# Mamba2's decay exponentials and first sums kept in accumulators, and the gating of the last eight tiles on GpSimd

## The chip, the cores and the metric

The kernel runs on one core of one Trainium2 chip, as one program for the five engines: TensorE (matmuls into accumulator banks, called pb0 to pb7), VectorE, ScalarE, GpSimd and SyncE, which starts the transfers. The metric is device time in microseconds. Three runs of the kernel before gave 2473.52, 2469.57 and 2472.18 us; the median is 2472.18.

## The reference, cut to what matters

The model is a two-layer hybrid block followed by a second two-layer block; the second layer of the second block has a Mamba2 mixer, on 256 positions. With 32 heads of 64 channels in four groups of eight heads, cut to what is computed:

```
z, xbc, dt = split(rms_norm(h) @ w_in)            # 2048, 3072, 32 columns
x, B, C    = split(silu(conv4(xbc)))              # 2048, 4*128, 4*128
dt         = softplus(dt + dt_bias);  A = -exp(a_log)
cum        = cumsum(dt * A)                       # along the 256 positions, per head
decay      = exp(where(causal, cum[l] - cum[s], -inf))
y          = einsum((C @ B^T per group) * decay, x * dt)   # one chunk of 256
y          = (y + d_skip * x) * silu(z)
y          = y * rsqrt(mean(y*y per group of 512) + eps) * gnorm
h          = h + y @ w_out
```

All is float32. A large matmul is done as three passes: both operands are split into a rounded upper part and the rest.

## The kernel before, in words

**Pieces.** A projection is done in pieces: 1024 rows of the input by 128 columns, 512 KB of weights. For a piece SyncE loads `raw`, ScalarE copies it rounded to `wh` (L359, `a_split`), GpSimd subtracts to get `wl` in four operations of 128x256 (L372, `g_split`), and TensorE runs 24 matmuls (L281). Four buffers of each kind are in rotation, and each engine prepares the piece three ahead. ScalarE's split for a piece waits for the matmuls of the piece four back.

**Lanes.** The order on each engine is that of the program. The same function `walk` is run once for each engine, with a table of what that engine does under a name. A projection is the foreground; it yields four times a piece, after each 6 matmuls. A background generator, here `ssd`, gets a turn for 0.9 of these yields. What an engine has no entry for in its table costs it nothing. So the queues of the engines are written in one common order, and semaphores hold them together. GpSimd's table had only the splits and a few other entries: it did not walk through `ssd`.

**The stage.** In front of the stage stand the first eight z tiles, dt and the eight B and C tiles. Then come 16 pieces of x (kind `xbc`) and the 8 later pieces of z (kind `zg`, tiles 8 to 15), with `ssd` as the background. For an x tile ScalarE makes the first tap of the convolution (`a_x`), VectorE three more (L3660, `v_x`), ScalarE the tanh, and VectorE the product that ends the silu (L3699, `v_late`), one tile late. For a z tile there are a tanh and one product (L3703).

**The background.** `ssd` takes steps t = 0 to 36, each with two halves. Head t has, in this order: `ssd_row` (first half, TensorE): cumulative sums are spread over the partitions by a matmul and the causal mask is added by another, 384 columns into bank 3 or 4 (3 + t % 2); `ssd_exp` (second half, ScalarE): two exponentials with the bias of the column, out of the bank into an SBUF buffer ER, one of four; `ssd_weigh` for head t-1 (second half, VectorE, L3839): ER times CB, the group's C·B product, into MR, one of four. Every second step: `ssd_turn` and `ssd_turned` transpose an x tile; `ssd_values` (second half, TensorE) multiplies two heads' MR with x into bank 5 or 6 (5 + j % 2), for tile j = (t-4)/2; `ssd_y` (first half, VectorE, L3857) makes the first sum of tile j = (t-6)/2, bank plus d_skip times x, into XC; `ssd_gated` (second half, VectorE, L3863) multiplies it with the gated z tile, as soon as that is done; `ssd_square` (ScalarE, L3867) squares it a step later. When tile 7 is squared, `ssd_norm(0, 1)` starts, one part each half-step: `gn_sum` (VectorE, L3900 and L3902), `gn_total` (TensorE, sums over partitions), `gn_ln`, `gn_root` (ScalarE), `gn_scale` (L3927), `gn_hi`, `gn_lo` (L3944). The same for groups 2 and 3 runs behind the output projection `odo`, whose pieces follow on directly.

**Waits around the change.** `ssd_row(t)` waits for exponential t-2, which frees its bank. `ssd_exp(t)` waits for weighing t-4 (its ER buffer). `ssd_values(j)` waits for weighings 2j and 2j+1, for the turned x tile, and for first sum j-2, which frees its bank. ScalarE's tanh and its exponential and logarithm need different tables, so that a table load comes in between.

## Time and profile before

| | us |
|---|---|
| median of three runs | 2472.18 |
| profiled execution | 2473.39 |
| its span, first to last instruction | 2471.6 |
| TensorE busy | 2361.9 (96%) |
| GpSimd busy | 2001.7 (81%) |
| VectorE busy | 1378.1 (56%) |
| ScalarE busy | 1350.9 (55%) |

Busy time is the union of an engine's instructions. A matmul's duration is that of one through the pipeline, while the next one starts some 0.12 us after it; to see how long a sequence takes, subtract start times. The same holds, by less, for VectorE and ScalarE: a successor starts about 0.08 us ahead of the printed end. The mean granted clock of TensorE over the span is 0.99 of 2.4 GHz. The x part of the stage lies from about 2084 to 2141 us, the z part until 2184, and the output projection follows.

### The profile page before, as it was taken

How to read it: one execution, taken by the hardware profiler on the slowest of the kernel's cores; microseconds unless marked ns; L12 is line 12 of the kernel's file. 1: busy time of each engine (PE TensorE's matmuls, PEld its weight loads, DVE VectorE, ACT ScalarE, POOL GpSimd, SP SyncE). 2: the span in 40 equal slices, each digit the busy share in tenths (PEclk: the TensorE clock that was granted, in tenths of full speed). 3: DMA queues.
4: the chain of work that ended last, by engine and by line, in shares of the span. 5: the costliest groups of instructions: out<-in, count | busy, mean ns of one | idle time of the engine just before them, and what ended most of it. 6: DMA issues, size and time to landing. Idle time of an engine off the chain costs nothing.

```text
span 2471.6 us, 51044 instructions
## 1 busy us (share of the span) xinstructions
PE 2361.9 (96%) x20054; PEld 2269.2 (92%) x20054; DVE 1378.1 (56%) x2481; ACT 1350.9 (55%) x2347; POOL 2001.7 (81%) x2171
## 2 busy tenths in 40 slices
PE   9999999999999999999999998889899998898999
PEld 8989999999999889999999998787899998798999
DVE  7784432457726865433458646644545447864550
ACT  5545555556645545556457646552554546656553
POOL 8987668899989977679899988350579997586997
PEclk9999999999999999999999999999999999999999
DMA  7554544456655554445456765130246665343665
GB/s 210 148 148 117 147 126 143 126 163 179 181 170 163 143 142 135 123 137 151 137 165 194 222 187 133 56 106 8 69 140 193 190 178 137 94 137 103 188 191 159
DMA packets 692381, 360.77 MB, mean 146 GB/s; under 512 B 13776, under 2 KB 689968, under 8 KB 692144
## 3 DMA queue, kind: packets, MB, share of 16 engines
q1 hardware_dynamic: 689168, 350.15, 49.5%
q10 hardware_dynamic: 2976, 7.36, 1.0%
q8 instruction: 161, 2.64, 0.4%
q14 instruction: 76, 0.62, 0.1%
HBM read 349.72 MB, written 1.05 MB: 142 GB/s over the span
## 4 chain that ended last, share of the span: by engine, by line
PE 69%; DVE 13%; POOL 8%; ACT 5%; issue 3%; DMA 2%; SPq 0%; ACTq 0%; DVEq 0%; POOLq 0%
PE pb L281 68%; POOL wl L372 8%; ACT wh L359 1%; ACT pool L309 1%; DVE bx L3660 1%; DVE pool L3839 1%; DMA raw<-in_w_in 1%; DVE u2l L680 1%; PE pb L584 1%; DVE pool L1177 0%; DVE pool L1176 0%; DVE pool L3699 0%; ACT bx L309 0%; DMA raw<-in_ffn_w 0%; DVE pool L643 0%
## 5 line engine op out<-in xcount | busy, mean ns | idle before, releaser
L372 POOL TENSOR_TENSOR wl<-raw,wh 128x256 fp32r<-128x256 f32 (+1 forms) x2164 | 1995.9, 954 | 457.2 <-ACT wh L359 436.9
L359 ACT ACTIVATE wh<-raw 128x1024 fp32r<-128x1024 f32 (+2 forms) x669 | 690.5, 1034 | 456.9 <-PE pb L281 233.2
L281 PE MATMUL pb<-xh,wh 128*128 128x272 f32 (+2 forms) x3104 | 926.9, 299 | 13.5 <-POOL wl L372 2.9
L281 PE MATMUL pb<-xl,wh 128*128 128x272 f32 (+2 forms) x3104 | 889.3, 287 | 0.0
L281 PE MATMUL pb<-xh,wl 128*128 128x272 f32 (+2 forms) x3104 | 889.2, 286 | 0.0
L281 PEld LDWEIGHTS pb<-xh,wh 128*128 128x128 f32 x3104 | 590.8, 190 | 34.2 <-POOL wl L372 9.6
L281 PEld LDWEIGHTS pb<-xl,wh 128*128 128x128 f32 x3104 | 591.1, 190 | 2.2
L281 PEld LDWEIGHTS pb<-xh,wl 128*128 128x128 f32 x3104 | 590.5, 190 | 0.0
L281 PE MATMUL pb<-pool 64*64 64x64 f32 (+9 forms) x2944 | 224.8, 254 | 40.7 <-DVE pool L1190 8.2
L281 PE MATMUL pb<-u2h,wh 128*128 128x256 f32 x840 | 239.1, 285 | 3.4 <-DVE u2l L680 3.4
L281 PEld LDWEIGHTS pb<-pool 64*64 64x64 f32 (+4 forms) x2944 | 168.4, 144 | 75.4 <-DVE pool L1190 10.4
L281 PE MATMUL pb<-u2l,wh 128*128 128x256 f32 x840 | 234.5, 279 | 0.0
L281 PE MATMUL pb<-u2h,wl 128*128 128x256 f32 x840 | 234.5, 279 | 0.0
L281 PE MATMUL pb<-hidh,wl 128*128 128x256 f32 (+1 forms) x704 | 200.0, 284 | 0.0
L281 PE MATMUL pb<-hidl,wh 128*128 128x256 f32 (+1 forms) x704 | 199.2, 283 | 0.0
L281 PE MATMUL pb<-hidh,wh 128*128 128x256 f32 (+1 forms) x704 | 199.1, 283 | 0.0
L309 ACT ACTIVATE pool<-pool 128x256 f32<-128x256 f32 (+8 forms) x167 | 118.4, 713 | 124.9 <-DVE pool L2084 56.3
L708 DVE TENSOR_TENSOR h<-h,pb 128x256 f32<-128x256 f32 (+1 forms) x80 | 34.0, 427 | 252.6 <-PE pb L281 252.4
L281 PEld LDWEIGHTS pb<-u2h,wh 128*128 128x128 f32 x840 | 157.9, 188 | 5.2 <-DVE u2l L680 4.4
L281 PEld LDWEIGHTS pb<-u2l,wh 128*128 128x128 f32 x840 | 157.9, 188 | 0.5
L281 PEld LDWEIGHTS pb<-u2h,wl 128*128 128x128 f32 x840 | 157.9, 188 | 0.0
L281 PE MATMUL pb<-dor,wh 128*128 128x272 f32 (+1 forms) x512 | 151.2, 295 | 3.0 <-DVE rgr L680 1.9
(428 smaller groups left out, 3640.1 us busy)
## 6 DMA issues: line engine op xcount, KB each, us to landing
raw<-in_w_in SPq DMA_DIRECT2D x208, 512.0 KB, 3.8
raw<-in_ffn_w SPq DMA_DIRECT2D x120, 512.0 KB, 4.0
raw<-in_w_ffn_in SPq DMA_DIRECT2D x88, 512.0 KB, 3.8
raw<-in_w_branch SPq DMA_DIRECT2D x48, 512.0 KB, 4.1
raw<-in_od_w_in SPq DMA_DIRECT2D x41, 512.0 KB, 3.8
raw<-in_w_ffn_out SPq DMA_DIRECT2D x32, 512.0 KB, 4.2
raw<-in_ev_w_in SPq DMA_DIRECT2D x20, 512.0 KB, 3.9
raw<-in_w_out SPq DMA_DIRECT2D x16, 512.0 KB, 4.1
```

What stands on the lines that cost most here:

```text
L281: return e.matmul(out, lhsT=l, rhs=r, start=a, stop=z, skip_group_check=True)
L309: return E.e.activation(o, i, f, bias=bias, scale=scale)
L359: E.e.activation(hi, src, ACT.Copy).then_inc(*sig("weight_hi", ("hi", g)))
L372: E.e.tensor_tensor(lo[:, s, :], src[:, s, :], hi[:, s, :].bitcast(F32), SUB).then_inc(*sig("weight_lo", *[("lo", g, i) for i in ks]))
L584: m = E.e.transpose(banks[r % 3][0:tn, i * P:(i + 1) * P], TB[:, j % 2, t0:t0 + tn], ident)
L680: e.scalar_tensor_tensor(out=lo[:, k, 0:n], in0=src[:, k, :], scalar=gain(gname, k), in1=hi[:, k, 0:n].bitcast(F32), op0=MLT, op1=SUB).the ...
L708: E.e.tensor_tensor(x, x, banks[place(p, j, r)][:, 0:p.n], ADD).then_inc(*sig("residual", ("out", r), ("h", E.nid, j)))
L3660: m = e.scalar_tensor_tensor(out=c[:, q:NS], in0=o[:, 0:NS - q], scalar=vc("scw", 4 * j + 3 - q), in1=c[:, q:NS], op0=MLT, op1=ADD)
L3839: e.tensor_tensor(m_, x, CB[:, g, :], MLT).then_inc(*sig("weigh", ("mr", hh)))
```

## The change

The exponentials are written back into banks 3 and 4, from which they come, and ER is gone. The weighing reads the bank. `ssd_row(t)` therefore waits for weighing t-2, and `ssd_exp` for no weighing. `ssd_weigh(t-1)` moves from the second half of step t to its first half, ahead of the first sum. The first sums of tiles 0 to 7 stay in banks 5 and 6, and VectorE's gating reads them there and writes XC; `ssd_values(j)` waits for gating j-2 as long as j < 10, and for the first sum j-2 after that. The gating of tiles 8 to 15 is done by GpSimd, which for this walks through `ssd` too. It has no other entry there, and waits for the first sum and the z tile.

```diff
     def ssd(E):
...
                 E.do("ssd_row", t)
+            if 1 <= t < 33:
+                E.do("ssd_weigh", t - 1)
             if t % 2 == 0 and 6 <= t < 37:
                 E.do("ssd_y", (t - 6) // 2)
...
-            if 1 <= t < 33:
-                E.do("ssd_weigh", t - 1)
...
     def pe_ssd_row(E, hh):
         e, B = E.e, banks[3 + hh % 2]
         if hh >= 2:
-            e.wait_ge(*at("er", hh - 2))
+            e.wait_ge(*at("mr", hh - 2))
...
     def a_ssd_exp(E, hh):
-        e, B, x = E.e, banks[3 + hh % 2], ER[hh % 4]
+        e, B = E.e, banks[3 + hh % 2]
         e.wait_ge(*at("row", hh))
-        if hh >= 4:
-            e.wait_ge(*at("mr", hh - 4))
-        else:
+        if hh == 0:
             e.wait_ge(*at("dtt"))
-        act(E, x[:, 0:NS], B[:, 0:NS], ACT.Exp, bias=CUT[:, 0, hh:hh + 1])
-        act(E, x[:, NS:384], B[:, NS:384], ACT.Exp, ...)
+        act(E, B[:, 0:NS], B[:, 0:NS], ACT.Exp, bias=CUT[:, 0, hh:hh + 1])
+        act(E, B[:, NS:384], B[:, NS:384], ACT.Exp, ...)

     def v_ssd_weigh(E, hh):
-        e, x, m_, g = E.e, ER[hh % 4], MR[hh % 4], hh // 8
+        e, x, m_, g = E.e, banks[3 + hh % 2][:, 0:384], MR[hh % 4], hh // 8
...
     def pe_ssd_values(E, j):
         if j >= 2:
-            e.wait_ge(*at("ssd_y", j - 2))
+            e.wait_ge(*at(*(("gz", j - 2) if j < 10 else ("ssd_y", j - 2))))
...
     def v_ssd_y(E, j):
         E.e.wait_ge(*at("val", 2 * j + 1))
-        E.e.scalar_tensor_tensor(out=XC[:, j, :], in0=XC[:, j, :], ..., in1=banks[5 + j % 2][:, 0:NS],
+        B = banks[5 + j % 2][:, 0:NS]
+        E.e.scalar_tensor_tensor(out=B if j < 8 else XC[:, j, :], in0=XC[:, j, :], ..., in1=B,
...
+    def g_ssd_gated(E, j):
+        if j >= 8:
+            E.e.wait_ge(*at("ssd_y", j))
+            E.e.wait_ge(*at("z", j))
+            E.e.tensor_tensor(XC[:, j, :], XC[:, j, :], Z[:, j, :], MLT).then_inc(*sig("gz", ("gz", j)))

     def v_ssd_gated(E, j):
-        E.e.wait_ge(*last("ssd_y"))
-        E.e.wait_ge(*at(*(("z_first", j // 2) if j < 8 else ("z", j))))
-        E.e.tensor_tensor(XC[:, j, :], XC[:, j, :], Z[:, j, :], MLT).then_inc(*sig("gz", ("gz", j)))
+        if j >= 8:
+            return
+        E.e.wait_ge(*last("ssd_v"))
+        E.e.wait_ge(*at("z_first", j // 2))
+        E.e.tensor_tensor(XC[:, j, :], banks[5 + j % 2][:, 0:NS], Z[:, j, :], MLT).then_inc(*sig("ssd_v", ("gz", j)))
```

## Rows read from the trace of the kernel before

**Rows 1.** By stretch: length, busy of PE, PEld, DVE, ACT, POOL; clock; DMA.
```profile
2094.00:2141.00 47.00, 43.29 (x349) 38.85 (x350) 45.82 (x79) 31.64 (x74) 34.28 (x40) 1.00 0.41 113
2141.00:2156.00 15.00, 9.53 (x55) 7.86 (x56) 9.48 (x20) 7.20 (x14) 4.86 (x7) 0.77 0.26 71
2156.00:2184.00 28.00, 26.80 (x223) 23.93 (x222) 22.63 (x39) 21.54 (x47) 21.92 (x24) 1.00 0.33 95
```
**Rows 2.** Line, engine, operation, shapes, xcount | busy us, mean ns | idle; VectorE.
```profile
L3839 DVE TENSOR_TENSOR pool<-pool 128x384 f32<-128x384 f32 x32 | 28.2, 881 | 0.0
L3863 DVE TENSOR_TENSOR pool<-pool 128x256 f32<-128x256 f32 x16 | 13.5, 846 | 0.2
```
**Rows 3.** The one line L3839: shortest, median, longest in ns.
```profile
L3839 DVE TENSOR_TENSOR pool<-pool x32: 541/1052/1097, 2089.2 to 2177.4; 128x384 f32<-128x384 f32 x32
```
**Rows 4.** Groups by shape, whole kernel, an addition out of an accumulator.
```profile
L708 DVE TENSOR_TENSOR h<-h,pb 128x256 f32<-128x256 f32 x48 | 20.0, 420 | 141.0 <-PE pb L281 141.0
```
**Rows 5.** Group of GpSimd's splits, 2200 to 2220.
```profile
L372 POOL TENSOR_TENSOR wl<-raw,wh 128x256 fp32r<-128x256 f32 x29 | 21.2, 768 | 0.0
```
**Rows 6.** Timeline (start us, us, what xcount [idle before <-releaser]), GpSimd, z part.
```profile
2167.22 18.78 POOL L372 TENSOR_TENSOR wl<-raw,wh 128x256 fp32r<-128x256 f32 x20 [2.45 <-ACT wh L359]
2188.31 6.32 POOL L372 TENSOR_TENSOR wl<-raw,wh 128x256 fp32r<-128x256 f32 x8 [2.31 <-ACT wh L359]
```
**Rows 7.** Timeline of VectorE, one x piece.
```profile
2132.05 1.50 DVE L3660 SCALAR_TENSOR_TENSOR bx<-pb,vec,bx 128x255 f32<-128x255 f32 x3
2133.47 0.41 DVE L3699 SCALAR_TENSOR_TENSOR pool<-tb,bx 128x256 f32<-128x256 f32 x1
2133.81 1.09 DVE L3839 TENSOR_TENSOR pool<-pool 128x384 f32<-128x384 f32 x1
2134.82 0.47 DVE L3857 SCALAR_TENSOR_TENSOR pool<-pool,vec,pb 128x256 f32<-128x256 f32 x1
2135.21 0.70 DVE L3839 TENSOR_TENSOR pool<-pool 128x384 f32<-128x384 f32 x1
2135.84 0.95 DVE L3863 TENSOR_TENSOR pool<-pool 128x256 f32<-128x256 f32 x1
2136.71 0.47 DVE L3660 SCALAR_TENSOR_TENSOR bx<-pb,vec,bx 128x255 f32<-128x255 f32 x1
```
**Rows 8.** Timeline of TensorE: values, first of 18 projection matmuls, the turn behind them.
```profile
2131.75 0.87 PE L281 MATMUL pb<-pool 128*64 128x256 f32 x8
...
2133.66 0.28 PE L281 MATMUL pb<-xh,wh 128*128 128x256 f32 x1
...
2135.77 0.38 PE L3793 MATMUL pb<-idone,pool 128*128 128x128 f32 x2
```
**Rows 9.** Timeline of TensorE, instructions ahead of which it was idle.
```profile
2098.00 0.41 PE L3793 MATMUL pb<-idone,pool 128*128 128x128 f32 x2 [0.73 <-DVE pool L3799]
...
2140.93 0.41 PE L3793 MATMUL pb<-idone,pool 128*128 128x128 f32 x2 [0.36 <-DVE pool L3799]
2145.94 1.22 PE L281 MATMUL pb<-pool,cst 128*128 128x256 f32 x2 [4.31 <-DVE pool L3902]
...
2165.81 0.41 PE L3793 MATMUL pb<-idone,pool 128*128 128x128 f32 x2 [1.20 <-ACT pool L3804]
2187.06 0.70 PE L281 MATMUL pb<-pool,cst 128*128 128x256 f32 x2 [2.02 <-DVE pool L3902]
```
**Rows 10.** Busy time by stretch: two with a low granted clock.
```profile
2145.90:2151.00 5.10, 5.06 (x23) 3.94 (x24) 1.88 (x4) 1.76 (x2) 0.00 (x0) 0.54 0.30 89
2188.00:2191.50 3.50, 3.50 (x17) 3.32 (x17) 0.07 (x1) 2.07 (x5) 3.15 (x5) 0.52 0.35 105
```
**Rows 11.** Groups by line and shape, ScalarE, in the stage.
```profile
L309 ACT ACTIVATE pool<-pb,pbuf 128x256 f32<-128x256 f32 x32 | 15.0, 468 | 0.0
...
L309 ACT ACTIVATE bx<-pb,vec 128x256 f32<-128x256 f32 x12 | 6.7, 560 | 8.2 <-DVE pool L3699 6.4 <-PE pb L281 1.6
```
**Rows 12.** The chain that ended last: start, us, what; behind the last z piece.
```profile
2184.94 0.47 DVE pool L3863
```

More of the change, by code:

```diff
@@ L3520, in program @@
     MR = [pv(16512 + 384 * i, [384]) for i in range(4)]
-    ER = [pv(18048 + 384 * i, [384]) for i in range(4)]
     def v_dt(E, p, j, r, g):
@@ L3715, in program @@
     V_EVAC["zg"], A_EVAC["zg"], PE_EVAC["zg"] = v_zg, a_zg, pe_zg
+    G_EVAC["xbc"], G_EVAC["zg"] = pe_x, pe_zg
     def ssd(E):
@@ L3856, in v_ssd_y @@
         E.e.wait_ge(*at("val", 2 * j + 1))
[L3857 to L3863 removed]
+        B = banks[5 + j % 2][:, 0:NS]
+        E.e.scalar_tensor_tensor(out=B if j < 8 else XC[:, j, :], in0=XC[:, j, :], scalar=vc("sd", j), in1=B,
+                                 op0=MLT, op1=ADD).then_inc(*sig("ssd_v", ("ssd_y", j)))
+    def g_ssd_gated(E, j):
[3 more added lines that the diff above has]
+            E.e.tensor_tensor(XC[:, j, :], XC[:, j, :], Z[:, j, :], MLT).then_inc(*sig("gz", ("gz", j)))
+    def v_ssd_gated(E, j):
+        if j >= 8:
[3 more added lines that the diff above has]
+        E.e.tensor_tensor(XC[:, j, :], banks[5 + j % 2][:, 0:NS], Z[:, j, :], MLT).then_inc(*sig("ssd_v", ("gz", j)))
     def a_ssd_square(E, j):
@@ L4133, in program @@
           "gn_ln": a_gn_ln, "gn_root": a_gn_root, "gn_hi": a_gn_hi}
-    GP = {"project": g_project, "begin": g_begin, "prime": g_prime, "rw_main": g_rw_main}
+    GP = {"ssd": ssd, "ssd_steps": ssd_steps, "late": pe_late, "ssd_gated": g_ssd_gated, "project": g_project, "begin": g_begin, "prime": g_prime, "rw_main": g_rw_main}
     walk(Lane("plan", Counting(), PLAN))
```

4 lines of the change are left out of this document (1 added, 3 removed).

## The prediction

> **What bounds the kernel now.** I read first the busy time by stretch for the Mamba2 stage [rows 1]. While the x projection runs (2094 to 2141) VectorE is busy for 45.8 of 47 us and TensorE for 43.3; GpSimd (34.3) and ScalarE (31.6) have room. From 2141 to 2156 TensorE is busy for only 9.5 of 15 us, at a granted clock of 0.77 on average. From 2156 to 2184 it is busy for 26.8 of 28. Everything outside this stage is untouched, and the end of the kernel follows this stage in series, so a microsecond that TensorE gains here should be a microsecond of the span.
>
> The groups by line and shape [rows 2] say why VectorE is full: 32 weighings (L3839, SBUF times SBUF) take 881 ns each and 16 gatings (L3863) 846 ns. The spread of one line is telling: 541 ns at least, 1052 in the median [rows 3]. So about half of a typical weighing is something other than its own work. The group of an addition of 128x256 with one input in an accumulator stands at 420 ns [rows 4], against 846 for a gating of the same size. GpSimd shows the other side: its 128x256 subtraction has a mean of 768 ns where VectorE has little to do [rows 5], and 18.78/20 = 939 ns in the z part [rows 6].
>
> Next, one x piece in VectorE's own order [rows 7]. By start times: three taps 1.42, the late silu product 0.34, weighing 1.01, first sum 0.39, weighing 0.63, gating 0.87; 4.66 us to the next taps. Over the x part, where GpSimd's 40 operations are ten pieces, VectorE has 45.8/10 = 4.6 us of work a piece, TensorE 4.3, ScalarE 3.2 [rows 1]. VectorE is the slowest, but by 0.3 us a piece only. From TensorE's timeline [rows 8] come the parts: 18 projection matmuls start within 2135.77 - 2133.66 = 2.11, so one takes 0.117 and a block of six 0.70; a row (384 and 256 columns against 256) 0.29; the values of a tile 0.80 (0.87 less the overlap).
>
> Last, where TensorE really waits [rows 9]: six waits for VectorE between 2098 and 2141 (first and last shown), 3.70 us together; one of 4.31 at 2145.94 for the first group total; about 1.2 more ahead of the second total, since 5.47 of the 15 us to 2156 are idle [rows 1]; 1.20 at 2165.81, for a ScalarE eviction; 2.02 at 2187.06. Two stretches behind such waits run at or near the lower clock level [rows 10]: 0.54 of 2.4 GHz for 5.1 us and 0.52 for 3.5 us, which costs 0.46 x 5.1 = 2.3 and 0.48 x 3.5 = 1.7 us.
>
> **The change part by part.**
>
> *Exponentials in the accumulator.* ScalarE still makes 32 pairs, the larger at 468 ns [rows 11], now written where they were read. No row shows a ScalarE write to an accumulator. From above it is bounded by the dearest eviction of this size, 560 (with two operands per partition), from below by as much the other way, 376. I take 468, so no change; 0.09 either way, twice a head, is +-0.3 us a piece, and ScalarE has 1.1 us to spare.
>
> *Weighing from the accumulator.* No row has 128x384 from there. From below 420 ns [rows 4], from above 1052 [rows 3]. I take 550, by the undisturbed weighing of 541: 881 - 550 = 0.33, times 32 = 10.6 us off VectorE.
>
> Two rules of the Trainium skill bear on this. SBUF — State Buffer, "Who interferes with whom", says that a VectorE instruction with two SBUF inputs competes with a GpSimd instruction that reads SBUF and one with a single such input does not; by it the whole excess over 541 goes in all 32, which is what I take, while a cause other than GpSimd would leave 1052 in the median and the sum at nothing. VectorE: DVE Perf Modes, the section on the TRN2 errata, speaks against the change: it gives an accumulator source 62 cycles more of fixed cost than an SBUF source, 65 ns, which would take 2.1 of the 10.6 us back. The rows show no such surcharge: the addition from the accumulator takes 420 ns for 256 columns, and the undisturbed weighing, both inputs in SBUF, 541 for 384; at one cycle a column, 133 ns for 128, the fixed parts are the same within 12 ns.
>
> *First sums j<8 stay in the accumulator, gating reads them there.* The sum's write to an accumulator is in no row; between 0.42, the addition out of one [rows 4], and 0.56, ScalarE's dearest [rows 11], I leave it at 0.47: 8 times 0.1 at most. The gating goes from 846 to 420 eight times: 3.4 us. Their banks are held until the gating, but values(j) asks for gating j-2, which VectorE reaches two half-steps after the sum and two before values(j): free, as long as VectorE keeps up.
>
> *Gating j>=8 to GpSimd.* 6.8 us leave VectorE. GpSimd gets eight operations of 770 to 940 ns, 6.2 to 7.5 us, in its FIFO between splits of weight pieces. GpSimd had idle times of 2.45 and 2.31 us around the last five splits [rows 6]. With VectorE's two-SBUF operations mostly gone, a piece's split falls from 18.78/5 = 3.76 to 4 x 0.768 = 3.1 [rows 5, 6]; with 0.77 for a gating that is 3.85 a piece, against 26.8/7 = 3.8 for TensorE there [rows 1]. So the splits hold out. Behind a waiting gating stand the splits, for which TensorE waits only after three prepared pieces: some 4 us of slack.
>
> *The new wait.* Row(t) now waits for weighing t-2 instead of exponential t-2, since bank 3 or 4 is occupied until then. That is not free. In the old trace TensorE is well ahead: it opens step 20 with the turn at 2135.77 [rows 8], when VectorE has just finished the weighing of head 17, begun at 2135.21; that of head 18, for which row(20) would wait now, stands behind the next taps, at 2138.9 or later [rows 7], 3 to 4 us later than the row. Now TensorE can be ahead by one step at most. Moving the weighing ahead to the first half of a step helps it. The loop at a piece's end: matmul ends, 0.2 until ScalarE's copy, 0.56 [rows 11], less its overlap 0.1, taps 1.42, late product 0.34 to 0.85, weighing 0.5, together 2.9 to 3.4. If the piece ended in front of a row, TensorE reaches the row that needs this weighing after a row and two blocks, 1.8 us (odd step), or with turn and values 2.8 (even step); about half of the pieces do. Cost: 0.2 to 1.2 us for five or six pieces, plus some 2.5 us at the start, where four z products of 128x512, each dearer than a gating, stand between the first weighings. I followed the twelve pieces: TensorE is 2.3 us late at piece 7, level at piece 11, and at the end of x15 about 0.8 us ahead of the old trace. A VectorE piece of 3.8 instead of 4.8 us does that; the old waits of 3.70 go, new ones of about 2.9 come.
>
> *The first group total.* The last x piece ended two blocks, a row and a wait ahead of the turn at 2140.93: 2140.93 - 1.40 - 0.29 - 0.36 = 2138.9. The total starts 7.1 us later, because VectorE is that far behind [rows 9]. Now: ScalarE, with 3.2 us of work a piece, has square 7 ready after about 2.8; VectorE does taps, late product and weighing 20 by 3.1 and the group's sum (512 and 256 columns, 0.66 + 0.42 undisturbed) by 4.2. That is 2.9 us sooner. The wait falls from 4.31 to about 1, and with it the fall of the clock, 2.3 us [rows 10]. Of it I count 1.5: behind total(0) a chain of ln, table load, two tanh, and now one weighing more ahead of the turned copy decides when total(1) starts.
>
> *The z part* had only 1.20 of wait, for ScalarE, which remains: 0, between -0.5 and +1.5 (the tighter row wait while VectorE has the norm's scalings to do).
>
> *The end.* The old chain after the last z piece is tanh, product, first sum 0.39 [rows 7], gating 0.47 [rows 12], the sums for group 2, total(2). VectorE now goes from sum to group 2 at once: total(2) 0.5 to 1 us sooner. But gating 15 waits on GpSimd behind split z15 and gating 14: about 2.5 us after the last matmul instead of 1.8, then square, table load, split, ln: total(3) about where it was. Together -0.3, from -1.8 (clock stays up) to +1.5.
>
> Sum: -0.8 - 2.9 - 1.5 + 0 - 0.3 = -5.5. Of the profiled execution, 2473.4 (span 2471.6 and 1.8 around it), that makes 2467.9; it lies 1.2 above the median of the runs, so 2466.7.
>
> **The rivals.**
>
> 1. *VectorE's relief is eaten by the row wait.* If a weighing takes 0.7 rather than 0.55, or each hop costs 0.1 more, every piece ends in a stall; the x part comes out 2 to 3 us longer than I reckon and only the group total gains: 2469.5 to 2472. For it: the 3 to 4 us by which row(20) would have had to wait. Against it: VectorE gets 1 us a piece.
>
> 2. *Slower: lock-step.* TensorE can't run ahead, so VectorE, never idle in the old x part, now waits for each piece's matmuls, while ScalarE's queue (the exponential behind tap copy, tanh and split) stretches the loop row, exponential, weighing, row beyond two steps, 4.6 us. At 0.8 us a piece over the old 4.66 for 12 pieces, minus the 4.4 of the total: +5, 2477. It decides once the loop takes 5.4 us; I add up 0.3 for the row, at most a piece's 3.2 on ScalarE [rows 1], 0.55 and 0.3 for hops: 4.35.
>
> 3. *More than I think.* The six waits go entirely, the z part loses its 1.2, and the clock stays at its upper level throughout (1.7 us at 2188 [rows 10]): 2461 to 2463.
>
> 4. *GpSimd in the way*: each gating holds the splits and TensorE enters the output projection short of weights, where GpSimd is busy without a pause [rows 5]. It gives back 2 to 4 us: 2469 to 2471. The 2.31 of idle time at 2188 speaks against it.
>
> **How the numbers follow.** Forecast (2464 to 2469.5) 0.55; rival 1 and 4 together 0.22; rival 2 0.11; rival 3 0.12. A change of 0.2%, 4.9 us, is about what a measurement of this kernel can tell from none: below 2467.2 is faster. Of the forecast's own range six parts in ten lie below it (0.33), with rival 3 0.45; same is 0.22 + 0.22 = 0.44; slower 0.11. Range for 8 in 10: 2462 to 2474.5.
>
> **What would show it.** Weighing at 0.5 to 0.6 us, gating j<8 at 0.42; VectorE's share of the x part from 97% to about 80%; TensorE's waits there with the weighing as releaser; the 4.31 down to 1 to 2, and no stretch at 0.54 behind it; eight gatings on GpSimd, with no wait of TensorE for a split. I am wrong if rows stall in nearly every step, or the first total is not over 4 us earlier.

## The result, and the profile after

The changed kernel is not faster, and in its first set of runs it is slower by little. Its median is 2479.36 us over 16 runs (2475.73 to 2493.33) against 2472.68 for the kernel before (16 runs, 2467.98 to 2481.0) on the same chip; the ratio is 1.0032, 95% interval 1.0020 to 1.0045. A second set of 12 runs of the changed kernel on another occasion (e19) gave 1.0010 (0.9988 to 1.0032), which taken alone doesn't tell it from the kernel before; the two medians of that set, 2476.94 and 2478.35, would by themselves give 0.9994. Both intervals leave out the forecast gain of 5.5 us (a ratio of 0.9978), and they overlap between 1.0020 and 1.0032, a loss of 5 to 8 us.

The prices of single instructions came out. The first fence has groups by line and shape of the changed kernel between 2080 and 2215 us (line, engine, shapes, count | busy us, mean ns | idle before), the second the one line of the weighing with its shortest, median and longest.

```profile
L372 POOL TENSOR_TENSOR wl<-raw,wh 128x256 fp32r<-128x256 f32 x108 | 83.5, 806 | 46.3 <-ACT wh L359 46.3
...
L3837 DVE TENSOR_TENSOR pool<-pb,pool 128x384 f32<-128x384 f32 x32 | 17.4, 549 | 8.1 <-ACT pb L309 4.9 <-PE pb L281 3.2
L309 ACT ACTIVATE pb<-pb,pbuf 128x256 f32<-128x256 f32 x32 | 14.2, 444 | 6.4 <-PE pb L281 6.4
...
L3863 POOL TENSOR_TENSOR pool<-pool 128x256 f32<-128x256 f32 x8 | 5.9, 753 | 1.0 <-DVE pool L3702 1.0
L3856 DVE SCALAR_TENSOR_TENSOR pb<-pool,vec,pb 128x256 f32<-128x256 f32 x8 | 3.8, 477 | 0.0
...
L3870 DVE TENSOR_TENSOR pool<-pb,pool 128x256 f32<-128x256 f32 x8 | 3.3, 415 | 0.1
```

```profile
L3837 DVE TENSOR_TENSOR pool<-pb,pool x32: 540/546/559, 2102.1 to 2192.4; 128x384 f32<-128x384 f32 x32
```

The weighing (now L3837) went from 881 to 549 ns and has no spread left (541 to 1097 in [rows 3], 540 to 559 here). The gating out of the accumulator takes 415 instead of 846 ns, the first sum into one 477, the larger exponential 444 instead of 468, a gating on GpSimd 753.

Next, busy time by stretch (columns as in [rows 1]), three stretches of the kernel before and four of the changed one. The last three are cut at the same matmuls in both: total(0) to total(1), total(1) to the first matmul of the output projection, and from there to total(3).

```profile
2145.90:2155.20 9.30, 8.13 (x46) 6.75 (x46) 3.89 (x10) 5.30 (x8) 1.02 (x2) 0.75 0.16 49
2155.20:2183.50 28.30, 27.06 (x221) 24.17 (x222) 23.43 (x40) 21.22 (x45) 22.22 (x24) 1.00 0.32 94
2183.50:2189.80 6.30, 4.28 (x29) 4.03 (x28) 3.87 (x7) 3.81 (x6) 3.98 (x7) 0.87 0.56 167
```

```profile
2108.00:2155.00 47.00, 44.37 (x358) 39.38 (x357) 36.15 (x78) 30.71 (x73) 28.77 (x40) 1.00 0.41 113
...
2159.90:2169.80 9.90, 7.79 (x46) 6.33 (x46) 4.13 (x10) 5.27 (x8) 2.58 (x5) 0.83 0.21 55
2169.80:2200.10 30.30, 28.65 (x220) 25.22 (x221) 16.50 (x32) 19.93 (x44) 20.19 (x27) 0.94 0.30 88
2200.10:2209.30 9.20, 4.50 (x29) 3.99 (x27) 3.39 (x6) 5.24 (x10) 5.52 (x8) 0.77 0.39 114
```

VectorE is busy for 36.2 of 47 us in the x part, not 45.8 [rows 1]. But the same work of TensorE takes longer in each later stretch: 9.9 for 9.3 us, 30.3 for 28.3, 9.2 for 6.3, and the clock that was granted is 1.00 in none of them. The second trace of the same kernel (e19) has 8.45, 32.25 and 7.70 us there, at 1.00, 0.89 and 1.00. So where the clock falls, and the 9.9, differ between executions of one kernel; the longer second and third stretch do not.

What TensorE waits for (us in total, times, longest), and ahead of which instructions it was idle (timeline; rows, then totals):

```profile
PE pb L281 <- DVE pool L3837: 7.3, 7, 1.6
PE pb L281 <- ACT rs L309: 2.4, 1, 2.4
PE pb L281 <- DVE pool L3909: 2.3, 1, 2.3
PE pb L281 <- issue: 1.8, 1, 1.8
PE pb L281 <- ACT pool L3804: 1.2, 1, 1.2
```

```profile
2106.15 0.44 PE L281 MATMUL pb<-cumr,selr 128*128 128x384 f32 x1 [1.29 <-DVE pool L3837]
2109.55 0.44 PE L281 MATMUL pb<-cumr,selr 128*128 128x384 f32 x1 [1.20 <-DVE pool L3837]
2116.00 0.44 PE L281 MATMUL pb<-cumr,selr 128*128 128x384 f32 x1 [0.84 <-DVE pool L3837]
...
2134.42 0.44 PE L281 MATMUL pb<-cumr,selr 128*128 128x384 f32 x1 [0.55 <-DVE pool L3837]
...
2158.17 0.44 PE L281 MATMUL pb<-cumr,selr 128*128 128x384 f32 x1 [1.52 <-DVE pool L3837]
2159.92 0.67 PE L281 MATMUL pb<-pool,cst 128*128 128x256 f32 x2 [1.19 <-ACT pool L3804]
...
2169.88 0.67 PE L281 MATMUL pb<-pool,cst 128*128 128x256 f32 x2 [1.82 <-issue]
...
2204.03 0.70 PE L281 MATMUL pb<-pool,cst 128*128 128x256 f32 x2 [2.34 <-DVE pool L3909]
...
2209.27 1.19 PE L281 MATMUL pb<-pool,cst 128*128 128x256 f32 x2 [2.35 <-ACT rs L309]
```

The old waits for the turned copy [rows 9] are gone; in their place stand waits of rows (`pb<-cumr,selr`) for a weighing, ahead of rows 3, 4, 6, 13 and 22. The wait ahead of total(0), at 2159.92, fell from 4.31 to 1.19, and still total(0) starts hardly sooner, since row 22 ahead of it is late. VectorE around that row (timeline):

```profile
2155.34 1.52 DVE L3659 SCALAR_TENSOR_TENSOR bx<-pb,vec,bx 128x255 f32<-128x255 f32 x3 [0.50 <-ACT bx L309]
2156.78 0.87 DVE L3698 SCALAR_TENSOR_TENSOR pool<-tb,bx 128x256 f32<-128x256 f32 x1
2157.57 0.55 DVE L3837 TENSOR_TENSOR pool<-pb,pool 128x384 f32<-128x384 f32 x1
2158.04 0.74 DVE L3907 TENSOR_TENSOR pool<-pool 128x512 f32<-128x512 f32 x1
2158.81 0.83 DVE L3909 TENSOR_TENSOR pool<-pool 128x256 f32<-128x256 f32 x1
```

Weighing 20 (2157.57) stands behind the taps and the late product of x15, and these behind ScalarE's first tap. The row starts 0.05 us after the weighing's end. The last two lines are the sum for the first group.

The end of the stage, GpSimd and then ScalarE (timelines):

```profile
2196.15 2.81 POOL L372 TENSOR_TENSOR wl<-raw,wh 128x256 fp32r<-128x256 f32 x4 [1.75 <-ACT wh L359]
2198.92 1.44 POOL L3863 TENSOR_TENSOR pool<-pool 128x256 f32<-128x256 f32 x2
2201.14 3.42 POOL L372 TENSOR_TENSOR wl<-raw,wh 128x256 fp32r<-128x256 f32 x4 [0.78 <-ACT wh L359]
2204.52 1.43 POOL L3863 TENSOR_TENSOR pool<-pool 128x256 f32<-128x256 f32 x2
```

```profile
2199.70 0.42 ACT L3874 ACTIVATE pool<-pool 128x256 f32<-128x256 f32 x1 [2.82 <-POOL pool L3863]
2200.02 1.04 ACT L359 ACTIVATE wh<-raw 128x1024 fp32r<-128x1024 f32 x1
...
2205.29 0.42 ACT L3874 ACTIVATE pool<-pool 128x256 f32<-128x256 f32 x1 [3.65 <-POOL pool L3863]
2205.98 0.42 ACT L3874 ACTIVATE pool<-pool 128x256 f32<-128x256 f32 x1 [0.28 <-POOL pool L3863]
2206.42 1.28 ACT L301 ACT_TABLE_LOAD   x1
...
2208.67 0.46 ACT L309 ACTIVATE rs<-pb,sm 128x256 f32<-128x256 f32 x1
```

This is a ring. ScalarE idles 2.82 us ahead of a square (L3874) for a gating on GpSimd. The gating stands behind GpSimd's split, the split waits 1.75 us for ScalarE's rounded copy, and ScalarE's next rounded copy (2200.02) stands behind the square; GpSimd's splits at 2201.14 can only start when it is done. The last two gatings wait behind these four splits, the last square comes at 2205.98, and the table load, the rounded copy and the logarithm (`rs<-pb`, 2208.67), which frees the accumulator for total(3), come after it.

**Where the time went.** Start times on TensorE's timeline cut the stage at the same matmuls in every kernel, counted in us from the first turn. "Low" is the sum over the three stretches behind total(0) of length times (1 - granted clock); it bounds from above what the slower clock cost. In the kernels with later totals a block of six matmuls and the eight matmuls of the values, 1.5 us together, stand ahead of total(0) instead of behind it, so that their way to total(0) has 1.5 us more of work and the next column as much less.

| kernel, one execution each | row 22 | total(0) | total(0) to first output matmul | from there to total(3) | in all | low |
|---|---|---|---|---|---|---|
| before | 57.33 | 62.17 | 37.53 | 6.26 | 105.96 | 3.1 |
| changed | 59.74 | 61.49 | 40.20 | 9.15 | 110.84 | 5.6 |
| changed, second trace (e19) | 59.17 | 60.92 | 40.70 | 7.70 | 109.32 | 3.6 |
| e1 gating back on VectorE | 59.71 | 61.46 | 39.94 | 5.22 | 106.62 | 3.5 |
| e2 changed, squares of j>=8 later | 59.16 | 60.91 | 40.85 | 6.07 | 107.83 | 3.6 |
| e4 before + gating on GpSimd | 57.33 | 62.18 | 39.30 | 11.19 | 112.67 | 3.9 |
| e5 before + exponentials, weighing early | 59.62 | 61.36 | 40.98 | 5.22 | 107.56 | 3.4 |
| e6 first sums, weighing early | 56.08 | 60.38 | 42.64 | 5.22 | 108.24 | 4.7 |
| e7 e1, weighing late | 74.55 | 76.30 | 39.89 | 5.22 | 121.41 | 1.7 |
| e8 before + the wait, weighing early | 65.22 | 67.22 | 44.66 | 5.22 | 117.10 | 6.8 |
| e10 e1, turned copy first | 59.70 | 61.23 | 40.94 | 5.22 | 107.39 | 3.6 |
| e12 e1, totals 0, 1 later | 59.64 | 61.64 | 37.77 | 5.22 | 104.63 | 1.8 |
| e13 first sums alone | 54.77 | 59.35 | 36.95 | 6.01 | 102.31 | 2.3 |
| e14 e13, totals 0, 1 later | 54.80 | 59.39 | 35.08 | 5.52 | 99.99 | 3.1 |
| e15 before, totals 0, 1 later | 56.84 | 61.70 | 33.07 | 5.54 | 100.31 | 0.0 |
| e16 e13, all totals later | 54.34 | 58.93 | 33.83 | 5.53 | 98.29 | 1.7 |
| e17 e14 + gating on GpSimd, squares later | 54.79 | 59.38 | 35.16 | 7.84 | 102.38 | 1.7 |

Against the kernel before, the changed one is 0.7 us sooner at total(0), loses 2.7 up to the output projection and 2.9 from there to total(3): +4.9. In the second trace it is 1.3 sooner, and loses 3.2 and 1.4: +3.4. Two traces of one kernel differ by 1.5 us, so smaller differences between single ones say little. Two columns repeat well, though: row 22 comes between 59.2 and 59.7 in all seven traces that have the exponentials in the accumulator and the weighing early, and the way from the first output matmul to total(3) takes 5.22 in all seven (e1, e5 to e8, e10, e12) that have every gating on VectorE and one of these two things or both. From total(3) to the end every one of these executions takes 280.4 to 282.2 us. The first trace of the changed kernel is of the slowest of its 16 runs (2493.33), and was 14.7 us late before the stage began (first turn at 2098.4 against 2083.8); the second (2475.39) began it at 2083.2. The other kernels begin it between 2080 and 2100, whatever they change: that part is scatter between executions, not the change.

### The profile page after: what moved, and what is told of

It is laid out like the page before. It is cut to its first block, busy times and chain, and to the rows that moved or that the text cites. A ratio compares the mean times of both kernels' runs of the same rounds, so it can differ in the third digit from the quotient of the medians.

```text
span 2491.5 us, 51013 instructions
## 1 busy us (share of the span) xinstructions
PE 2368.5 (95%) x20054; PEld 2273.9 (91%) x20054; DVE 1376.5 (55%) x2473; ACT 1351.8 (54%) x2347; POOL 1993.2 (80%) x2179
## 3 DMA queue, kind: packets, MB, share of 16 engines
HBM read 349.72 MB, written 1.05 MB: 141 GB/s over the span
## 4 chain that ended last, share of the span: by engine, by line
PE 65%; POOL 12%; DVE 12%; ACT 5%; issue 4%; DMA 2%; SPq 0%; ACTq 0%; DVEq 0%; POOLq 0%
PE pb L281 63%; POOL wl L372 12%; ACT wh L359 1%; ACT pool L309 1%; DVE bx L3659 1%; DVE pool L1177 1%; DVE pool L1176 1%; DMA raw<-in_w_in 1%; PE pb L584 1%; ACT bx L309 1%; DMA raw<-in_ffn_w 0%; DVE pool L643 0%; DVE bx L690 0%; DVE pool L1042 0%; DVE pool L1200 0%
```

## The experiments

Ratios are to the kernel before, from 12 runs each (6 of e7, 11 of e8), with their 95% interval. Ratios can be compared across the experiments, medians can't: the kernel before had a median of 2472.38 us in the set of e1 to e5, 2476.16 in that of e6 to e10, 2476.56 in that of e12 to e15 and 2478.35 in that of e16 to e19. Of the changed parts, "exponentials" means exponentials in the accumulator with row(t) waiting for weighing t-2, "first sums" the sums and gatings of tiles 0 to 7 in the accumulator.

**e1: the changed kernel with all gatings on VectorE.**

```diff
     def v_ssd_gated(E, j):
         if j >= 8:
-            return
+            E.e.wait_ge(*at("z", j))
+            E.e.tensor_tensor(XC[:, j, :], XC[:, j, :], Z[:, j, :], MLT)...
+            return
```

> The changed kernel with the gating of tiles 8 to 15 on VectorE again (SBUF times SBUF, about 0.85 us each); exponentials and first sums stay in accumulators. Theory RING (ScalarE's square waits for GpSimd's gating, which stands behind a split, which waits for ScalarE's rounding, which stands behind the square): the 10.8 us of ScalarE waits for L3863 on GpSimd go, the third and fourth group totals move from 3.9 and 9.2 us after the first output-projection matmul back to about 3.4 and 6.2, and the kernel is 3 to 4 us faster than the changed one: 2475 to 2476 where before is 2472.7. Theory LOCK-STEP (the row's wait for the weighing carries the whole loss): not more than 1 us changes, 2478 to 2480.

2475.53 us, ratio 1.0006 (0.9990 to 1.0022); stage 106.62, 4.2 us less than the changed kernel and 2.7 less than in its second trace. Nearly all of it lies behind the first output matmul: 5.22 us to total(3) instead of 9.15 and 7.70. Total(2) comes 3.00 us behind that matmul, 0.6 sooner than before (3.59), although VectorE has all its gatings again; the changed kernel has 3.91 and 3.14 there. The x part is that of the changed kernel to 0.03 us, so GpSimd has no part in the loss there.

**e2: the changed kernel with the squares of tiles 8 to 15 three steps behind their gating instead of one.**

```diff
-                squares.append(ungated.pop(0))
-                E.do("ssd_gated", squares[0])
+                j = ungated.pop(0)
+                squares.append((j, t + (1 if j < 8 else 3)))
+                E.do("ssd_gated", j)
```

> The changed kernel with the gating left on GpSimd, but the squares of tiles 8 to 15 on ScalarE three steps behind their gating instead of one. The same work on the same engines. RING: the order alone was at fault; GpSimd gets its roundings in time, the last gating ends within 3 us of the last z piece instead of 5.8, and the kernel is 2 to 4 us faster than the changed one (2475 to 2477). Rival (GpSimd's eight gatings cost their own time, 8 x 0.74 us, in front of the splits): at most 1 us is won, 2478 to 2480.

2476.19 us, ratio 1.0008 (0.9990 to 1.0026); from the first output matmul to total(3) 6.07 us, against 9.15 and 7.70. Only ScalarE's order differs, so this is what the ring cost: 1.6 to 3.1 us of the 2.5 to 3.9 by which the changed kernel is behind e1 there. The smaller numbers compare traces whose clock was 1.00 in this stretch; the 9.15 fell in one with 0.77. The last gating ends 2.7 us behind the first output matmul, where it ended 5.8 and 4.4 behind it.

**e4: the kernel before with only the gating of tiles 8 to 15 on GpSimd.**

```diff
     def v_ssd_gated(E, j):
+        if j >= 8:
+            return
...
-    GP = {"project": g_project, ...
+    GP = {"ssd": ssd, "ssd_steps": ssd_steps, "late": pe_late, "ssd_gated": g_ssd_gated, "project": g_project, ...
```

> The kernel before with one part alone: gating of tiles 8 to 15 on GpSimd; exponentials and sums as before. RING: slower than before by 3 to 4 us (2476), the loss at the totals behind the last z piece, with ScalarE waiting for GpSimd's gating for about 10 us. LOCK-STEP: within 1 us of before, since VectorE's 6.8 us are off a full engine and rows are free to run ahead.

2483.14 us, ratio 1.0035 (1.0016 to 1.0055): this part alone costs no less than the whole change. Up to total(1) the stage is that of the kernel before to 0.2 us, behind it 1.8 and 4.9 us are lost. Its waits, ScalarE's squares for GpSimd and TensorE's totals for VectorE:

```profile
ACT pool L3876 <- POOL pool L3865: 14.4, 5, 4.4
PEld pb L281 <- DVE pool L3911: 9.2, 2, 4.6
PE pb L281 <- DVE pool L3911: 8.7, 2, 4.4
```

ScalarE stands still for 14.4 us in five squares, and total(2) waits 4.4 instead of 2.0. The splits were not the trouble: TensorE waits for none in the stage.

**e5: the kernel before with the exponentials and the earlier weighing.**

```diff
-            e.wait_ge(*at("er", hh - 2))
+            e.wait_ge(*at("mr", hh - 2))
...
-        act(E, x[:, 0:NS], B[:, 0:NS], ACT.Exp, ...
+        act(E, B[:, 0:NS], B[:, 0:NS], ACT.Exp, ...
```

> The kernel before with one part alone: exponentials stay in their banks, rows wait for the weighing, weighing in the first half of a step. VectorE is relieved by 32 x 0.33 us. LOCK-STEP: slower than before by 3 to 5 us (2475.5 to 2478), waits of 0.5 to 1.5 us in front of rows 3, 4, 6 and 22, 5 us or more in all up to the first group total. RING alone: not slower than before, since neither queue is tied to the other; perhaps 1 us faster.

2477.75 us, ratio 1.0015 (0.9997 to 1.0032); stage 107.56, 1.6 us over before. Row 22 comes at 59.62, as in the changed kernel (59.74): this part alone makes that x part, although it takes 10.6 us off VectorE (32 weighings at 550 ns instead of 881).

**e6: first sums alone, and the earlier weighing, with the exponentials in SBUF.** It is e1 with ER put back.

```diff
-            e.wait_ge(*at("mr", hh - 2))
+            e.wait_ge(*at("er", hh - 2))
...
-        act(E, B[:, 0:NS], B[:, 0:NS], ACT.Exp, ...
+        act(E, x[:, 0:NS], B[:, 0:NS], ACT.Exp, ...
```

> The changed kernel with exponentials in SBUF again (rows wait for the exponential) and the gating of tiles 8 to 15 on VectorE again; what is left of the change is that first sums 0 to 7 stay in banks 5 and 6, gated there, and the weighing in the first half of a step. VectorE saves 8 x 0.42 = 3.4 us and no engine gets a tighter wait that matters. LOCK-STEP: rows run ahead again, TensorE's waits for VectorE in the x part shrink from 3.7 us to 1 to 2 and the first total comes 1 to 3 us earlier than in the kernel before: 2469 to 2471. Rival (TensorE's own work is the bound there, whatever VectorE does): within 0.5 us of before in the stage.

2474.71 us, ratio 0.9996 (0.9980 to 1.0013); stage 108.24. Without the row wait row 22 is at 56.08, 3.6 us sooner than in e1. But from total(0) to the output projection it takes 42.64 us, the longest of the kernels whose rows aren't tied, with a wait of 2.16 ahead of total(1). e13 tells where that comes from.

**e7: e1 with the weighing back in the second half of the step.**

```diff
-            if 1 <= t < 33:
-                E.do("ssd_weigh", t - 1)
             if t % 2 == 0 and 6 <= t < 37:
...
+            if 1 <= t < 33:
+                E.do("ssd_weigh", t - 1)
```

> Exponentials and first sums in accumulators, gating on VectorE, and the weighing back in the second half of its step, as in the kernel before. LOCK-STEP: the row's loop gets longer by what VectorE has in a half step, the waits in front of rows grow from 5.4 us up to row 22 to 8 us or more, and the kernel is 2 to 5 us slower than with the weighing in the first half (2478 to 2481). Rival (the position means nothing, the loop is bound by the taps): within 1 us of 2475.5.

2490.03 us, ratio 1.0054 (1.0033 to 1.0075); stage 121.41, 14.8 over e1. What TensorE waits for:

```profile
PE pb L281 <- DVE pool L3837: 21.1, 16, 2.1
```

Sixteen rows wait instead of seven. This is the lock-step that rival 2 described; the changed kernel escapes most of it by the move of the weighing.

**e8: the kernel before with the new wait and the earlier weighing alone; exponentials and sums in SBUF.**

```diff
-            e.wait_ge(*at("er", hh - 2))
+            e.wait_ge(*at("mr", hh - 2))
```

> The kernel before, with exponentials in SBUF, where only row(t)'s wait is the new one (for weighing t-2) and the weighing stands in the first half of a step: the price of the wait without the relief. LOCK-STEP: VectorE stays full at 4.6 us a piece plus the waits for each piece's matmuls that it never had, so 5 to 10 us slower than before in the stage up to the first total (2477 to 2483). Rival (the wait is harmless, writing the exponentials to an accumulator is what costs): within 1 us of before.

2484.16 us, ratio 1.0039 (1.0022 to 1.0056); stage 117.10, 11.1 over before.

```profile
PE pb L281 <- DVE pool L3839: 11.1, 10, 2.6
```

e5 differs from it only in where the exponentials lie, and is 9.5 us shorter. So the relief from the accumulator gives 9.5 us back, where the wait together with the earlier weighing costs 11.1. How the 11.1 divides is not shown, for no run has the earlier weighing alone; up to total(0) it is 5.1. Of either number some 3.5 us can be the clock (low 6.8 here, 3.1 before, 3.4 in e5).

**e10: e1 with the turned copy ahead of the exponential in ScalarE's step.**

```diff
+                if t % 2 == 0:
+                    E.do("ssd_turned", t // 2)
                 E.do("ssd_exp", t)
-                if t % 2 == 0:
-                    E.do("ssd_turned", t // 2)
```

> Exponentials and first sums in accumulators, gating on VectorE, and ScalarE's and VectorE's eviction of the turned x tile ahead of the exponential of its step instead of behind it. The first total waits for the eviction of turn 11, which stands behind exponential 22, and that behind the late row 22. If this chain sets the total: the wait of 1.19 us in front of the first total falls to below 0.5, the total comes 0.7 us earlier, and the lower clock behind it may go (up to 2 us more): 2473 to 2475. Rival (VectorE's group sum sets it anyway): no change in the first total.

2477.42 us, ratio 1.0007 (0.9990 to 1.0025). Ahead of total(0) the wait for the turned tile goes, and one of 0.97 us for VectorE's group sum stands there instead of 1.19: that eviction held total(0) up by 0.2 us only, and neither the 0.7 us nor the 2473 to 2475 that I expected came. The group sum stands behind weighing 20 in VectorE's order, and that is what row 22 waits for, too.

**e12: e1 with totals 0 and 1 half a step later on TensorE.**

```diff
         E.do("gn_sum", gb)
-        E.do("gn_total", ga)
+        if ga:
+            E.do("gn_total", ga)
         yield
+        if not ga:
+            E.do("gn_total", ga)
         E.do("gn_ln", ga)
```

and the same for `gb`.

> Exponentials and first sums in accumulators, gating on VectorE, and the totals of groups 0 and 1 on TensorE half a step later (behind the values of the step instead of right behind turn and row), with their logarithms where they were. In the changed kernel the two totals are followed by stretches at the lower clock level. Theory CLOCK (the z part lost 2 us because waits of 1.2 and 1.8 us in front of the totals are each followed by a slow stretch): both waits fall under 0.5 us, the z part (first total to first output-projection matmul) goes from 39.9 back to 36 to 37.5, and the kernel is at 2471 to 2473. Rival (the z part lost time to the row's wait): the z part stays over 39 us.

2480.00 us, ratio 1.0009 (0.9992 to 1.0026); stage 104.63, 2.0 under e1. The waits ahead of the totals go (under 0.25 for total(0), 0.32 for total(1)), and one of 1.43 for a row and one of 1.05 for a turn come. The z part takes 37.77, but 1.5 us of its 2.2 less is work that now stands ahead of total(0). In its runs the gain doesn't show: the interval is that of e1.

**e13: first sums alone, weighing in the second half as before.** It is e6 with the weighing moved back, as in e7.

> The kernel before with the first sums of tiles 0 to 7 in banks 5 and 6 and their gating there, and nothing else: weighing in its old place, exponentials in SBUF, gating 8 to 15 on VectorE. The run with the weighing in the first half had its first total 1.8 us earlier than before and lost 5 us in the z part. If that loss comes from the weighing's place (it stands ahead of the turned tile for which the second total waits): x part 1 to 2 us shorter than before, z part as before within 0.7 us, kernel 2470 to 2472. Rival (it comes from the sums themselves): z part again 2 us or more longer.

2470.49 us, ratio 0.9986 (0.9969 to 1.0003); stage 102.31, 3.65 under before. Against before, VectorE loses only the 3.4 us of the eight gatings, and yet row 22 comes 2.6 us sooner and total(0) 2.8 sooner, better than the whole change: the waits of the x part go from 3.70 to 1.94. Against e6, which has the same instructions on every engine, it is 5.9 us shorter, 5.7 of them between total(0) and the output projection. So the earlier weighing costs that here, up to 2.4 us of it through the clock (low 4.7 against 2.3). The wait ahead of total(1) is 1.16 here and 2.16 there. The trace names no releaser for it ("issue"), but in both kernels total(1) starts 0.1 us after VectorE's copy of the turned tile ends (L3800, 2150.11 here, 2154.62 there), and in e6 that copy stands behind one more weighing, which itself waits 0.74 us for its exponential. New in e6 is, too, a wait of 1.89 for a turned copy, 89 us behind the first turn. With the weighing early, total(1) waited 1.82 to 2.16 us in every kernel whose totals were not moved; with it late, 1.17 at most.

**e14: e13 with totals 0 and 1 half a step later (diff of e12).**

> First sums 0 to 7 in accumulators alone, and the totals of groups 0 and 1 half a step later. A candidate to beat the kernel before. CLOCK: the wait of 4.3 us in front of the first total falls to about 2.5 and may no longer be followed by a slow stretch; 3 to 5 us less than before: 2468 to 2470. Rival (TensorE meets the same late VectorE in the next row or turn): 0 to 2 us less.

2469.76 us, ratio 0.9970 (0.9953 to 0.9986): faster than the kernel before by 0.3%, where neither set of the changed kernel was. Stage 99.99. The wait fell to 2.53 as expected, but the slow stretch behind it stayed (0.63 over 8.5 us). That the later totals add to what e13 has is not shown by the runs: the intervals of e13 and e14 overlap by far.

**e15: the kernel before with totals 0 and 1 half a step later, and nothing else.**

> The kernel before with the totals of groups 0 and 1 half a step later and nothing of the change. CLOCK: the waits in front of the totals fall from 4.3 and 1.2 us to about 3 and 0.3, 1 to 3 us less than before (2470 to 2472). Rival: what the totals no longer wait for, the next turn waits for; within 0.5 us of before in the stage.

2474.13 us, ratio 0.9991 (0.9969 to 1.0012). Stage 100.31, 5.7 under before. Its two stretches behind total(0):

```profile
2156.50:2163.10 6.60, 5.86 (x47) 5.32 (x47) 3.90 (x10) 5.85 (x11) 1.10 (x2) 1.00 0.21 61
2163.10:2189.60 26.50, 25.36 (x207) 22.90 (x208) 23.37 (x40) 20.56 (x44) 22.18 (x24) 1.00 0.35 100
```

The first had 9.30 us at a clock of 0.75 for the same 46 or 47 matmuls, now 6.60 at 1.00; the wait ahead of total(1) is 0.4 shorter, the rest goes with the clock. The second has 14 matmuls less, the 1.5 us that now stand ahead of total(0). So up to 3.1 of the 5.7 us go with a clock that this one execution had (low 0.0 for 3.1), and the ratio shows no gain that is clear of noise.

**e16: e13 with all four totals half a step later.**

```diff
         E.do("gn_sum", gb)
-        E.do("gn_total", ga)
         yield
+        E.do("gn_total", ga)
         E.do("gn_ln", ga)
```

> e13 (first sums in accumulators, exponentials in SBUF and weighing in the second half as before, gating on VectorE) with each of the four group totals one half-step later on TensorE (the previous kernel of this kind moved only totals 0 and 1). If the wait of 2 us before total 2 and the slow stretch behind it are TensorE asking too early: that wait falls below 1.3 us and the stage from the first turn ends 1 to 2 us below e14, at 98 to 99, ratio 0.996. Rival: the late total pushes ln, table load and scaling of group 2 out, which set the end here: stage 100 to 102, ratio 0.997 to 0.999.

2469.06 us, ratio 0.9969 (0.9954 to 0.9985), that of e14. Stage 98.29, 1.7 under e14. The wait ahead of total(2) is 1.32 instead of 2.02, about what I gave for it; but the totals 2 and 3 come at the same distance from the first output matmul (5.53 for 5.52), since a block of six is only done ahead of the wait. The 1.7 us are elsewhere: 0.5 ahead of total(0), and 1.25 in the stretch behind it, where the clock was 0.63 in e14 and 0.77 here. The cause that I had named for them is not shown.

**e17: e14 with the gating of tiles 8 to 15 on GpSimd and their squares three steps behind (diffs of e4 and e2).**

> e13 with the gating of tiles 8 to 15 on GpSimd, their squares on ScalarE three half-steps later, and totals 0 and 1 a half-step later: GpSimd gating without the row wait and with the ring square-gating-split-rounding loosened. If the GpSimd gating costs only through that ring and through late totals: TensorE never waits for a split and the stage is within 2 us of e14 (98 to 102), ratio 0.996 to 0.999. If GpSimd is in itself the wrong place for these products (0.74 us against 0.47, and behind splits in its order): stage 103 or more, ratio 0.998 to 1.001, with total 3 over 4 us after total 2 as in the changed kernel.

2473.69 us, ratio 0.9982 (0.9967 to 0.9997); stage 102.38, between the two expectations. At the first output matmul it is level with e14 to 0.1 us, but by chance: it has 1.2 us more of waits in the z part (1.70 and 0.62 ahead of turns, for 1.14), and got that back behind total(0), where the clock was 0.77 instead of 0.63. Behind the output matmul total(3) comes at 7.84 instead of 5.52. GpSimd and ScalarE at the end:

```profile
2177.73 3.25 POOL L372 TENSOR_TENSOR wl<-raw,wh 128x256 fp32r<-128x256 f32 x4
2180.94 1.60 POOL L3867 TENSOR_TENSOR pool<-pool 128x256 f32<-128x256 f32 x2
```

```profile
2181.88 0.42 ACT L3878 ACTIVATE pool<-pool 128x256 f32<-128x256 f32 x1 [2.65 <-POOL pool L3867]
```

No ring is left: from 2169.47 on GpSimd has no wait for a rounded copy up to its last gating. Still the last two gatings stand behind four splits (3.25 us) in GpSimd's order, with the squares, the table load and total(3) behind them. So the place itself costs 2.3 us at the end and the ring comes on top; a row wait has no part in either.

**e19: the changed kernel again.**

> The changed kernel once more, unaltered. If its loss is all in the Mamba2 stage: the stage from its first turn again takes 110.8 +-1 us, the ratio is 1.002 to 1.0035, and a profiled execution that is later at the stage's start than the kernel before (2098 against 2084) does not recur by rule: the start lies anywhere from 2080 to 2100, as in the other kernels. If part of the loss lies ahead of the stage (other code in the engines' streams): the start is again at 2095 or later, and the ratio above 1.004.

2476.94 us, ratio 1.0010 (0.9988 to 1.0032); first turn at 2083.2, stage 109.32. The stage lies 0.5 us under the range that I gave, the ratio under its 1.002 to 1.0035, and the start is that of the kernel before (2083.8): no part of the loss lies ahead of the stage.

## Why the prediction was wrong

The forecast was -5.5 us; one set of runs says +0.32%, the other +0.10%, the two traces of the stage +4.9 and +3.4. Two terms of the sum failed first of all: the new wait of the rows (-0.8, measured +2.4 and +1.8 at row 22) and the end (-0.3, measured +2.9 and +1.4). Step by step:

- **Prices of the instructions: right.** Weighing 549 ns (forecast 550), gating j<8 415 (420), first sum into the accumulator 477 (470), the larger exponential 444 (468, bound 376 to 560), GpSimd's gating 753 (770 to 940, so a little under). For the weighing I had rested on the rule of the Trainium skill that a VectorE instruction with two SBUF inputs competes with GpSimd's reads of SBUF and one with a single such input doesn't (SBUF — State Buffer, "Who interferes with whom"). The trace agrees: with one input in the accumulator the longest of 32 is 559 ns, where it was 1097, and GpSimd's splits between 2080 and 2215 us fell as well, from a mean of 888 ns to 806. The surcharge of 62 cycles for an accumulator source that the Trainium skill lists (VectorE: DVE Perf Modes, the section on the TRN2 errata) isn't there: the shortest weighing is 540 ns from the accumulator and was 541 from SBUF.

- **VectorE's relief: right in size, wrong in worth.** Its share of the x part fell from 97% to 36.2/47 = 77% (forecast about 80%). The relief was worth 9.5 us (e8 against e5), but all of it went into the new wait, none into the time. VectorE now idles behind ScalarE's first tap, ScalarE behind TensorE (views of waits, the x and z part together):

```profile
ACT bx L309 <- PE pb L281: 16.0, 12, 2.6
DVE bx L3659 <- ACT bx L309: 13.5, 11, 3.2
```

- **The row wait (-0.8 for the x part): the step that failed first.** I followed the pieces and had new waits of 2.9 us and TensorE 0.8 us ahead at the end. The waits are 5.40 (1.29, 1.20 and 0.84 at rows 3, 4 and 6; 0.55 at 13; 1.52 at 22), 4.88 in the second trace, instead of 2.9. The start took 3.3 and 2.8 of them, for 2.5. At row 21, right behind the last matmul of x15, TensorE is 1.2 us behind the kernel before (0.6 in the second trace) and not 0.8 ahead, and row 22 adds 1.2 more. What I had missed there: row 22 waits for weighing 20 behind the taps and the late product of the last x tile. I had followed the pieces to the end of x15 and not to that row, though row 21, two blocks and a turn come to 0.29 + 1.40 + 0.17 = 1.9 us by my own parts, against a loop of 2.9 to 3.4. e5 gives these waits without the rest of the change, e8 what they and the earlier weighing cost without the relief, 11.1 us. Rival 2 had this mechanism and its sign; its lock-step in every piece is e7's. Rival 1 had the eaten relief at the right place, but with a gain left over.

- **The first group total (-2.9): wait right, gain too large.** The wait fell to 1.19 ("about 1"). From row 21 to total(0) it takes 5.4 us instead of 7.2, so 1.9 of the 2.9 came; I had 4.2 us for that way. On VectorE the late product took 0.87 and the group's sum 0.74 + 0.83, where I had 0.34 to 0.85 and 0.66 + 0.42. The rest was lost ahead of it, in the row waits: total(0) comes 0.7 us sooner (1.3 in the second trace) instead of 3.7.

- **The clock behind it (-1.5): no gain came.** Low clock took at most 3.1 us before, and 5.6 and 3.6 in the two traces after. In the first, a wait of 1.2 instead of 4.3 didn't keep the clock up: it is 0.54 from 2160.4 to 2164.0, and falls again behind total(1) and total(2). In the second it is 1.00 at the same place, behind the same two waits (1.52 and 1.19), and falls to 0.59 later, from 2166 to 2170 in the z part. The fence has two stretches of the first trace, then one of e19:

```profile
2160.40:2164.00 3.60, 3.60 (x19) 2.64 (x18) 1.13 (x3) 1.76 (x2) 0.00 (x0) 0.54 0.56 150
...
2205.00:2214.00 9.00, 6.65 (x30) 6.20 (x29) 3.80 (x6) 6.20 (x10) 6.11 (x9) 0.50 0.29 84
...
2144.60:2148.20 3.60, 3.60 (x32) 3.13 (x31) 1.16 (x3) 2.70 (x3) 0.00 (x0) 1.00 0.55 152
```

- **The z part (0, -0.5 to +1.5):** the waits there and ahead of total(1) sum to 0.35 + 1.82 + 1.57 = 3.74 for 1.17 + 1.20 = 2.37 before, +1.4, at the end of my range; all in all total(0) to the output projection takes 2.7 us more, and 3.2 in the second trace. The move of the weighing, which I had counted as help only, has a hand in it: e6 against e13 loses 5.7 us here, and the wait ahead of total(1) is longer in every kernel that has it, as long as the totals stand where they stood. How much of the changed kernel's 2.7 is due to it and how much to the clock is open.

- **The end (-0.3): the other step that failed.** It missed by 3.2 us in the first trace, as much as the row wait, and by 1.7 in the second. I let gating 15 end 2.5 us behind the last z matmul; it ends at 2204.52 + 1.43 = 2205.95, 5.8 behind the first output matmul at 2200.1 (4.4 in the second trace), and total(3) is 2.9 us later instead of about where it was. Total(2), forecast 0.5 to 1 us sooner, comes 0.3 later in the first trace and 0.5 sooner in the second. I had asked only whether TensorE would wait for a split (rival 4), and it never does in the stage. I did not follow the queue the other way round, from gating to square to ScalarE's rounded copy to GpSimd's split and back to the next gating. e2 opens that ring and gets 1.6 to 3.1 us back, e1 takes the gating away from GpSimd and gets 2.5 to 3.9; in e17, without a ring, GpSimd's order still costs 2.3.

What is open: e12 and e15 gain 2.0 and 5.7 us in their one trace of the stage, and their ratios, 1.0009 and 0.9991, show less than that or nothing; single traces scatter by more than a microsecond. The parts of the loss are read from traces: the ratios of e1, e2 and e5 (1.0006 to 1.0015) overlap with both intervals of the changed kernel. Whether e16 is better than e14 can't be told either. The gain of the first sums with later totals over the kernel before (0.9970 and 0.9969) is shown by both kernels that have them without further changes.

## What to carry to other kernels

A result left in the accumulator made the reader cheaper here (881 to 549 ns) but held the bank until it was read. If TensorE was ahead of that reader, it pays with its own lead, and the relief has to be larger than that price; here it was 9.5 us of relief against 11.1 for the wait and the move that softened it. Take the part of such a change that ties nothing new; here eight gatings alone made the stage 3.65 us shorter in their trace (ratio 0.9986, 0.9969 to 1.0003), and the whole change made it longer. Follow a new wait past the end of the stretch that it was worked out for, to the first point where the engine has no other work. Before work goes to another engine, follow its result round through every in-order queue until it comes back to the same engine, and ask where in that engine's order the last one stands. Asking for a result that TensorE waits for half a step later shortened that wait (4.31 to 2.80 in e15, 1.19 to under 0.25 in e12); that it makes the kernel faster by itself is not shown.

## What the hardware showed that was not expected

The granted clock fell behind short waits too: to 0.54 after two waits of 1.52 and 1.19 us within 2 us (changed kernel, first trace), and to 0.63 over 8.5 us in e14 after one of 2.53. But in the second trace of the changed kernel, the same code with the same two waits, it stayed at 1.00, as it did in e2 and e5, which have these two waits as well; in e1, which has them too, it fell to 0.60. And e15, with a wait of 2.80, kept 1.00 throughout, where the kernel before had fallen after 4.31 [rows 10]. So neither the length of the wait nor the code alone decides it; what does, no run here tells. An execution at 1.00 behind a wait is no proof that the change kept the clock up. ScalarE saves next to nothing by writing to the accumulator: 468 to 444 ns for 256 columns.
